# A two-layer hybrid decoder step: the first two weight chunks of each mixer projection loaded one stage earlier

### What does this kernel compute?

```python
for layer in range(DEPTH):
    if layer % 2 == 0:
        mix, rows, win, h, c = even_mixer(x, ...)   # ends in: out = cat([o_nsa, y_lru]) @ w_out
    else:
        mix, s, c, g = odd_mixer(x, ...)            # ends in: out = cat([y, o]) @ w_out
    x = layer_norm(ALPHA * x + mix, ...)
    f, fb = conv_ffn(x, ...)                        # (gelu(gate) * val) @ w_down, after a causal conv
    x = layer_norm(ALPHA * x + f, ...)
```

### Which lines change?

Two chunks of each projection are now loaded by `load_ahead`, called by SyncE in the block before: in the sample attention for the first projection, in the last block of the state-space stage for the second. The space of the raw buffers is held free there (`w_raw_room`), and some buffers of the attention and of the state-space stage are placed elsewhere or given back earlier for that. The two small tables are issued behind the projection's weights.

```diff
+        self.w_ahead = [nc.alloc_semaphore(name=f"w_ahead{r}") for r in range(2)]
+        self.n_ahead = 0
+    def w_raw_room(self):
+
+        return self.buf("w_raw_room", [P, 16 * P], F32, self.w_at)
+
+    def load_ahead(self, sp, w_dram, n):
+
+        raw = self.raw_ahead = self.at("w_raw_ahead", [P, 2, 8, P], F32, self.w_at)
+        for r in range(2):
+            sp.dma_start(raw[:, r, 0:n, :], w_dram[r, :, 0:n, :]).then_inc(self.w_ahead[r], 16)
+        self.n_ahead += 16
...
 # sample_attention
             @block.sync
             def _(sp):
+                net.load_ahead(sp, io["w_mix0"], 8)
                 net.all_stored(sp)
...
 # SplitWeights
-        self.raw = net.at("w_raw", [P, self.raws, size, P], F32, net.w_at)
+        self.raw = net.raw_ahead if ahead else net.at("w_raw", [P, self.raws, size, P], F32, net.w_at)
...
+        if i < self.raws and self.loaded:
+            return
         if i >= self.raws:
             sp.wait_ge(self.low_done, i - self.raws + 1)
...
-        act.wait_ge(self.landed[r], 16 * (i // self.raws + 1))
+        if self.loaded and i < self.raws:
+            act.wait_ge(self.net.w_ahead[r], self.loaded)
+        else:
+            act.wait_ge(self.landed[r], 16 * (i // self.raws + (0 if self.loaded else 1)))
...
 # dense_early and dense_late
-                ffn.load_small(sp)
                 mix.on_sync(sp)
+                ffn.load_small(sp)
                 ffn.on_sync(sp)
...
 # ssd, last block
             @block.sync
             def _(sp):
+                net.load_ahead(sp, io["w_mix1"], 6)
                 net.all_stored(sp)
...
 # even_mixer
-            qT, kT = sb("qT", [P, 4, T]), sb("kT", [P, 2, T])
+            prompt_st = st.enter_context(ExitStack())
+            qT = prompt_st.enter_context(net.buf("qT", [P, 4, T]))
+            kT = sb("kT", [P, 2, T])
...
+        st.enter_context(net.w_raw_room())
         past = SamplePast(net, st)
         prompt_attention(net, past, kv, gates, qT, kT, wc, wv4, cat, c)
+        prompt_st.close()
         sample_attention(net, past, kv, gates, kT, qTs, wc, cat, c)
```

More of the change, by code:

```diff
@@ L445, in __init__ @@
         self.ids = sb("ids", [1, NB * PAGES], I32)
+        self.ptok, self.vwin = sb("ptok", [P, NB, PAGES, 3 * P]), sb("vwin", [P, NB, PAGES, P])
         self.kslc, self.kwin = sb("kslc", [P, NB, PAGES * P]), sb("kwin", [P, NB, 512])
-        self.ptok, self.vwin = sb("ptok", [P, NB, PAGES, 3 * P]), sb("vwin", [P, NB, PAGES, P])
         self.ids_landed, self.landed = net.sem("ids_landed"), net.sem("past_landed")
@@ L475, in sample_attention @@
         sb = lambda n, s: st.enter_context(net.buf(n, s))
+        pT, probs = sb("pTs", [P, 2, TT, P]), sb("probs", [P, 2, T])
         ckT, cv = sb("ckTs", [P, NB, 32]), sb("cv", [32, NB, P])
@@ L480, in sample_attention @@
         imp, cand, pick = sb("imp", [P, 4, 8]), sb("cand", [P, 4, 6]), sb("pick", [P, 4])
-        probs, pT = sb("probs", [P, 2, T]), sb("pTs", [P, 2, TT, P])
         nmx, row_sum, mx = sb("nmx", [P, 8]), sb("row_sum", [P, 8]), sb("mx1", [P, 8])
@@ L672, with __init__ @@
 class SplitWeights:
-    def __init__(self, net, slots, size, *sources, held=None, together=1):
-        self.net, self.slots, self.held = net, slots, held
+    def __init__(self, net, slots, size, *sources, held=None, together=1, ahead=0):
+        self.net, self.slots, self.held, self.loaded = net, slots, held, ahead
         self.chunks, self.tiles, self.chunk_no = [], [], {}
@@ L1862, in dense_early @@
     with ExitStack() as st:
-        wt = SplitWeights(net, 3, 8, (io["w_mix0"], KD, 8), (io["w_up"][0], 2 * FM, KD), (io["w_down0"], KD, FM), (io["w_odd"], OddProject.M, KD))
+        wt = SplitWeights(net, 3, 8, (io["w_mix0"], KD, 8), (io["w_up"][0], 2 * FM, KD), (io["w_down0"], KD, FM), (io["w_odd"], OddProject.M, KD), ahead=net.n_ahead)
         up, odd_m0 = KD, 2 * KD + 2 * FM
@@ L1875, in _ @@
             def _(sp):
+                mix.on_sync(sp)
                 ffn.load_small(sp)
-                mix.on_sync(sp)
                 ffn.on_sync(sp)
@@ L1911, in dense_late @@
     with ExitStack() as st:
-        mix_wt = SplitWeights(net, 4, 6, (io["w_mix1"], KD, 12), together=2)
+        mix_wt = SplitWeights(net, 4, 6, (io["w_mix1"], KD, 12), together=2, ahead=net.n_ahead)
         wt = SplitWeights(net, 3, 8, (io["w_up"][1], 2 * FM, KD), (io["w_down1"], KD, FM), held=mix_wt)
@@ L2609, in ssd @@
         two_heads = hs_p[0:NH, :]
+        st.enter_context(net.w_raw_room())
         cm = sb("cm", [P, NB, 2, NS])
-        y_tok, eat = sb("y_tok", [NS, 1024]), sb("eat", [NS, NH])
+        y_tok = st.enter_context(net.buf("y_tok", [NS, 1024], F32, net.SBUF[1] - 4 * NH - 4096))
+        eat = st.enter_context(net.buf("eat", [NS, NH], F32, net.SBUF[1] - 4 * NH))
         EA_sum, EA_done, heads_made, cm_zeroed, cm_done, off_s_done, eat_done, y_scaled, y_turned = (net.sem(n) for n in (
```

### What does the profiler show before the change?

One profiled execution on the slowest core, in us unless ns is written; L12 is line 12 of the kernel. 1 busy time (PEld: TensorE's weight loads), 2 busy tenths in 40 slices (PEclk: granted clock), 3 DMA queues, 4 the chain that ended last, 5 costly groups with the idle time before them and its releaser, 6 DMA issues. The chain is left out here.

```text
span 2064.4 us, 31526 instructions
## 1 busy us (share of the span) xinstructions
PE 1891.9 (92%) x12982; PEld 1715.8 (83%) x12982; DVE 1041.5 (50%) x1828; ACT 687.7 (33%) x1355; POOL 351.7 (17%) x514
## 2 busy tenths in 40 slices
PE   8997998988999999999998969788779899999997
PEld 8985555587999999998798968545469899999997
DVE  6563553156766663237463234336564766666224
ACT  4642452135433332225253221111132633333123
POOL 0110220022322220111100010123103122222110
PEclk9995798698999999998899988568689999999998
DMA  5202720030322222222212230100132222222221
GB/s 188 72 23 63 217 81 2 1 112 31 96 85 85 83 80 77 85 82 69 70 62 72 85 123 1 46 0 1 82 102 62 70 84 82 82 83 80 85 85 62
DMA packets 52049, 152.42 MB, mean 74 GB/s; under 512 B 7090, under 2 KB 18802, under 8 KB 51266
## 3 DMA queue, kind: packets, MB, share of 16 engines
q1 hardware_dynamic: 51906, 150.40, 23.1%
HBM read 138.12 MB, written 16.39 MB: 75 GB/s over the span
## 5 line engine op out<-in xcount | busy, mean ns | idle before, releaser
L748 PE MATMUL ps<-x_high,w_high 128*128 128x288 f32 x2288 | 692.9, 303 | 25.3 <-DVE x_low L1416 14.9
L749 PE MATMUL ps<-x_low,w_high 128*128 128x288 f32 x2288 | 683.7, 299 | 0.0
L750 PE MATMUL ps<-x_high,w_low 128*128 128x288 f32 x2288 | 681.2, 298 | 0.0
L748 PEld LDWEIGHTS ps<-x_high,w_high 128*128 128x128 f32 x2288 | 437.4, 191 | 34.9 <-DVE x_low L1416 21.5
L725 DVE TENSOR_TENSOR w_low<-w_raw,w_high 128x1024 fp32r<-128x1024 f32 (+1 forms) x215 | 258.2, 1202 | 385.2 <-ACT w_high L720 385.1
L750 PEld LDWEIGHTS ps<-x_high,w_low 128*128 128x128 f32 x2288 | 439.3, 192 | 0.0
L749 PEld LDWEIGHTS ps<-x_low,w_high 128*128 128x128 f32 x2288 | 438.5, 192 | 0.3
L720 ACT ACTIVATE w_high<-w_raw 128x1024 fp32r<-128x1024 f32 (+1 forms) x215 | 221.7, 1032 | 414.5 <-PE ps L750 367.3
L748 PE MATMUL ps<-g_high,w_high 128*128 128x288 f32 x704 | 209.0, 297 | 1.7 <-ACT ub L857 1.7
L749 PE MATMUL ps<-g_low,w_high 128*128 128x288 f32 x704 | 210.0, 298 | 0.0
L750 PE MATMUL ps<-g_high,w_low 128*128 128x288 f32 x704 | 209.2, 297 | 0.0
(11 more groups left out here) (421 smaller groups left out, 2556.2 us busy)
## 6 DMA issues: line engine op xcount, KB each, us to landing
w_raw<-in_w_up SPq DMA_DIRECT2D x88, 512.0 KB, 3.6
w_raw<-in_w_odd SPq DMA_DIRECT2D x36, 512.0 KB, 3.3
w_raw<-in_w_down SPq DMA_DIRECT2D x32, 512.0 KB, 3.5
w_raw<-in_w_even SPq DMA_DIRECT2D x19, 512.0 KB, 3.5
ptok<-in_cache_tok SPq DMA_DIRECT2D x32, 192.0 KB, 2.6
w_raw<-in_w_down SPq DMA_DIRECT2D x16, 384.0 KB, 3.1
w_raw<-in_w_mix SPq DMA_DIRECT2D x16, 384.0 KB, 3.1
w_raw<-in_w_mix SPq DMA_DIRECT2D x8, 512.0 KB, 3.8
```

The lines of the kernel that those rows point to most:

```text
L748: pe.matmul(out, self.high[:, s, at, :], high(k)[:, cols], start=(k == 0), stop=False)
L749: pe.matmul(out, self.high[:, s, at, :], low(k)[:, cols], start=False, stop=False)
L750: return pe.matmul(out, self.low[:, s, at, :], high(k)[:, cols], start=False, stop=(k == kt - 1))
```

### How long did it take before?

| what | value |
|---|---|
| runs before | 2066.75, 2053.62, 2076.45 us (median 2066.75) |
| profiled execution: its time, its span | 2066.19 us, 2064.4 us |
| TensorE busy | 1891.9 us (92% of the span) |
| VectorE, ScalarE, GpSimd busy | 1041.5, 687.7, 351.7 us |
| mean granted clock of TensorE | 0.907 of full speed |
| idle of TensorE ahead of the products of L748 that wait for the split mixer output (cat_low) | 25.0 us in 3 waits, the longest 14.0 |

### What happened to the run time?

New time over old: 0.9934, so faster.

The changed kernel takes 0.9934 of the time before (95% interval 0.9906 to 0.9962), from 20 runs of each, whose medians are 2058.65 us and 2080.86 us. The ratio leaves out the slow runs of each kernel, those more than 1.5% above its fastest, and so is not the ratio of these two medians (0.9893). Taken on 2066.75 us the ratio is a gain of 13.6 us, with an interval from 7.9 to 19.4 us. The runs of each kernel lie far apart (2053.62 to 2106.97 us before, 2044.37 to 2090.92 us after), so the ratio carries the verdict, and the traces must carry the reason. The two profiled executions have spans of 2064.4 us (clock 0.907) and 2051.6 us (clock 0.910).

A forecast was written before the change was run, and what follows sets the result against it. TensorE was taken to bound the kernel, busy 1891.9 of 2064.4 us. Gains of 4.8 and 4.7 us at the two projections, some 9.5 together, gave 2066.75 - 9.5 = 2057 us, range 2043 to 2071 us.

The forecast's parts named there:

- The sum: Start of both mixer projections: removing the weight transfer and table issues ahead of it gains about 4.8 and 4.7 us, some 9.5 together.
- on the path: Start of both mixer projections: all of the wait from the first transfer issue to the first split counts in the kernel's time.
- Time: Whole kernel: 2066.75 - 9.5 = 2057 us, range 2043 to 2071; within 1% 0.83, faster by over 1% 0.13.
- The tables: Both projections: the two small tables' issues leave the path with the transfer; behind the weights they are wanted only at projection's end.
- The early loads are not late: First load has the whole sample attention and an idle queue; second, 0.75 MB behind 4.5 MB of stores, has 8.8 us wait.
- The pace behind the first chunk: Both projections: splits, VectorE's part and the pace from the third chunk on stay, only earlier.
- The slow stretch: Start of each projection: TensorE's short slow stretch should move along rather than vanish.
- The clock as the way to slower: Granted clock, 0.907 on average: 0.01 less costs 21 us, giving 2078 us; chance of slower by over 1% 0.04.

### Why was the prediction right, and what it could not see?

**The main cause is the wait for the first weight chunk at the start of the two mixer projections, which the early loads take away.** TensorE's idle time ahead of its first product there fell from 9.97 to 5.02 us and from 13.96 to 9.19 us, 9.72 us together. Without the early loads, and with all else of the change kept, the idle times were 8.60 and 13.10 us and the time 0.9984 of before (0.995 to 1.0018); the whole change gives 0.9934 (0.9906 to 0.9962). The two intervals overlap, so it is the idle times that show the cause.

**The sum.** The prediction took the stretch from the meeting of the engines to ScalarE's first split of a weight chunk as the gain, 4.8 + 4.7 = 9.5 us. The traces show 4.95 + 4.77. It also held that this lies on the path. Four more transfers of the first chunk at each projection lengthened the idle times by 26.6 us and the span by 26.5 us; the stretches behind gave back at most some 1.6 us.

**Time.** 2057 us was forecast and the median is 2058.65 us, but that closeness is partly luck, since the median of before moved from 2066.75 to 2080.86 us with more runs. The ratio is the better measure: 13.6 us, with 7.9 to 19.4 us as its interval. That holds the 9.7 us of the waits; whether the change is worth some 4 us more can't be told from it.

**The tables.** The prediction counted their issues and the transfer behind them as one piece, and both went. With the tables alone moved behind the weights, the idle times fell by 1.20 + 1.20 us; with early loads and the tables ahead, they were 5.01 and 9.19 us, the same as with the whole change. So the table order is worth 2.4 us alone and nothing at these two places beside the early loads.

**The early loads are not late.** It was argued that the sample attention's idle queue has room for the first projection's chunks, and that 0.75 MB behind 4.5 MB of state stores has room for the second's. Both held: the first landed 3.9 us after their issue at 328.6 us and were wanted at 406.2, the second took 13.3 us to land, and it was 20 us until the split. SyncE still waited 7.8 us for the other engines after its stores (8.8 before).

**The third chunk and the clock.** The pace behind the first chunk did stay: the third one is split 5.93 us after the first (5.85 before). The slow stretch at the start moved along, as was said. Busy times and granted clock (PEclk) at the first projection, first before and then after:

```profile
core 0: us, PE busy (x) PEld busy (x) DVE busy (x) ACT busy (x) POOL busy (x), PEclk, DMA share, GB/s
420.00:423.00 3.00, 2.89 (x12) 2.89 (x13) 1.86 (x3) 0.30 (x2) 0.00 (x0) 0.50 0.70 186
424.00:428.00 4.00, 2.91 (x22) 2.67 (x21) 3.98 (x6) 3.43 (x6) 0.00 (x0) 1.00 0.57 192
```

```profile
409.00:413.00 4.00, 3.78 (x16) 3.78 (x17) 1.98 (x3) 1.22 (x2) 0.00 (x0) 0.50 0.77 184
414.00:418.00 4.00, 3.57 (x27) 3.34 (x26) 4.00 (x7) 2.63 (x5) 0.00 (x0) 1.00 0.46 139
```

Before the rest the clock was 1.00 in both (399 to 402 us after, 403 to 406 us before). Five us of rest in place of ten did not keep it at this upper level (1.00 is 2.4 GHz, 0.50 is 1.2 GHz). The Trainium skill, "TensorE: Matmul & The Clock Gate", section "Part 1: The HAM clock gate", says that the lower level is the default and activity lifts it. These rows agree: 0.50 in the first stretch behind the rest, 1.00 in the next.

**What it could not see.** The 12.8 us between the two profiled spans are not the change's alone. The last attention piece ended 5.94 us earlier in the execution after, since the sample attention, from the first scores of its compressed branch to its last sum, took 59.8 us there and 67.6 us in the one before:

```profile
L516 PE MATMUL ps<-ckTs,qTs x32: 237/238/258, 341.4 to 341.7; 64*32 64x32 f32 x32
...
408.97 0.42 DVE L657 TENSOR_TENSOR so<-so,so_tmp 128x256 f32<-128x256 f32 x1
```

```profile
343.27 0.39 PE L529 MATMUL ps<-ckTs,qTs 64*32 64x32 f32 x32 [2.29 <-DVE grow L620]
...
403.06 0.43 DVE L670 TENSOR_TENSOR so<-so,so_tmp 128x256 f32<-128x256 f32 x1
```

The rival, that the new placement or the early load is what makes it short, falls: it took 67.5 us with the whole change but the table order, and 59.8 us with the old placement and no early load. The busy times and granted clock from 341 to 409 us, of the changed kernel with the tables ahead and then of the kernel before with only the tables moved:

```profile
341.00:409.00 68.00, 61.10 (x510) 37.63 (x510) 18.66 (x62) 12.99 (x34) 0.00 (x0) 0.65 0.00 1
```

```profile
341.00:409.00 68.00, 54.00 (x512) 33.30 (x512) 20.70 (x67) 14.04 (x42) 0.00 (x0) 0.76 0.03 9
```

So 5.94 + 9.72 = 15.7 us were gained up to the two first products, and 2.9 us of that went again in the stretches behind them. That is within their spread over the seven profiled executions: 1082.9 to 1088.5 us from the first product of the first projection to the last RECIPROCAL ahead of the second, and 547.5 to 549.6 us from the second projection's first product to the end. Why the clock comes out one way or the other in an execution, and whether the change shifts how often, was not settled.

**The clock as the way to slower.** The prediction priced 0.01 of mean clock at 21 us. Each run's mean granted clock is on record, and the times follow it: a straight line through the 20 runs of the changed kernel gives 18.7 us for 0.01, one through 23 runs of the kernel before 19.4 us, and the runs lie within some 1.6 us (standard deviation) of their line. In one run of the changed kernel with the early load of the second projection alone the mean was 0.895 (0.907 before). Its span was 19.6 us longer although its idle times were 1.54 + 4.77 us shorter, which leaves 25.9 us, 24.4 of them lost ahead of the sample attention; the prediction's sum gives 1891.9 x 0.012 / 0.907 = 25.0.

**Times at one clock.** At a mean clock of 0.909 these lines give 2056.8 us for the changed kernel and 2062.8 us for the one before; they give 2058.4 us for the changed kernel with the tables ahead of the weights and 2061.7 us for it without the early loads (the last three from runs taken together). So the early loads show in the times as well. The mean also counts the rests, which stood at 0.50 (410 to 420 us before), so a kernel with less rest has a higher mean, and 6.0 us is less than the whole gain. By an estimate, 9.72 us less at 0.50 lift the mean by 9.72 x (0.907 - 0.50) / 2064 = 0.0019, worth some 3.6 us more.

### What carries over to other kernels?

Where every engine meets before a block begins, look at the first transfer of the block: if its data doesn't depend on the block before, issue it there, and the gain can be read from one trace as the stretch from the meeting to the first use (9.5 us read here, 9.72 found). Judge a gain of half a per cent by the idle times at the place itself, since spans of single executions of one kernel differed by more than that. To learn whether a wait lies on the path, lengthen it several times over: 26.6 us more of it gave 26.5 us more of span.

### What was not expected of the hardware?

The sample attention, with the same instructions, took either 59.7 to 59.8 us or 67.3 to 67.6 us, in three and in four of the seven profiled executions (all variants of these two kernels), and the granted clock goes with it (0.75 to 0.76 against 0.65 to 0.67 from 341 to 409 us, in the six that lie alike). The matmuls of its selected branch show both levels. Of the kernel before, and then of the same kernel with only the tables moved (duration min/median/max in ns):

```profile
L540 PE MATMUL ps<-kslc,qTs x32: 589/1056/1060, 347.6 to 390.9; 64*32 64x512 f32 x32
```

```profile
L540 PE MATMUL ps<-kslc,qTs x32: 589/834/1060, 349.3 to 384.8; 64*32 64x512 f32 x32
```

A full TensorE did not always have the upper level: in the prompt attention of the run with the second early load alone it was busy 130.69 of 132 us at a granted clock of 0.66, where the run without early loads had 0.86 in the same 132 us.

A weight chunk that was first in the queue could be split 3.4 to 3.9 us after its issue (five cases), and one behind the two small tables after 4.08 us at the first projection and 3.93 us at the second.
